# The gates of a pair's slots as float32r products of high and low parts, summed by VectorE

## The edit

The gates get a second form, `gq_parts`: the float32r rounding of each gate and, beside it, what the rounding left. The gate product takes `sel` as float32r and this two-column block, so each kind (H, L) fills two columns of PSUM. ScalarE's copy of the gates is dropped; VectorE adds the two columns with a reduction from PSUM into `gs` at the end of turn 10, ahead of the next selection, and raises a new semaphore, `gs_ready`. ScalarE waits for it before it scales the output of H, and TensorE before the first second product of each expert. The two new VectorE operations that form `gq_parts` run once.

```diff
--- before.py
+++ after.py
@@ -337,6 +337,7 @@
         lgT = carve(14864, S)
         RAW6 = 15392
         router_w = carve(17440, KT, NE)
+        gq_parts = over("gq_parts", 17504, NT * NE * 2).rearrange("p (t e a) -> p t e a", t=NT, a=2)
 
         yLh, yLl = (nc.alloc_sbuf_tensor_at(name, [P, D], F32R, offset=xT_at + 4 * (2 * NF * LIGHT + at))[:]
                     for name, at in (("yLh", -2 * D), ("yLl", -D)))
@@ -514,6 +515,7 @@
         yL_lo = sem("yL_lo")
         selT_psum = sem("selT_psum")
         selT_ready = sem("selT_ready")
+        gs_ready = sem("gs_ready")
         spread = sem("spread")
         last_half = sem("last_half")
         with_low_out = sem("with_low_out")
@@ -1160,8 +1162,7 @@
                 def selections_turned(i):
 
                     act.wait_ge(selT_psum, nth(p, i))
-                    nc.scalar.activation(selT.rearrange("p e s -> p (e s)"), pb[:, 2, :], ACT.Copy)
-                    nc.scalar.activation(gs, pb[:, 5, 0:2], ACT.Copy).then_inc(selT_ready, 1)
+                    nc.scalar.activation(selT.rearrange("p e s -> p (e s)"), pb[:, 2, :], ACT.Copy).then_inc(selT_ready, 1)
 
                 def light_silu(i, j):
 
@@ -1215,7 +1216,7 @@
                         if 1 <= u <= NF // 2:
                             hidden_hi(i, u - 1)
                         if u == UNITS - 1:
-                            act.wait_ge(selT_ready, nth(p, i))
+                            act.wait_ge(gs_ready, nth(p, i))
                             act.wait_ge(w_used, unit_end(p, "H", i, u))
                             nc.scalar.activation(yHh.rearrange("p (a c) -> p a c", a=2), pb[:, 1:3, :], ACT.Copy,
                                                  scale=gs[:, 0:1]).then_inc(yH_hi, 1)
@@ -1748,8 +1749,8 @@
                     for e, kind in enumerate("HL"):
                         q = column(kind, i)
                         for t in range(NT):
-                            mm = nc.tensor.matmul(pb[:, 5, e:e + 1], sel[:, t, e * P:(e + 1) * P].bitcast(F32),
-                                                  gq[:, t, q:q + 1], start=(t == 0), stop=(t == NT - 1))
+                            mm = nc.tensor.matmul(pb[:, 5, 2 * e:2 * e + 2], sel[:, t, e * P:(e + 1) * P],
+                                                  gq_parts[:, t, q, :], start=(t == 0), stop=(t == NT - 1))
                     mm.then_inc(selT_psum, 1)
 
                 def spread_outputs(i, t):
@@ -1821,6 +1822,7 @@
                         else:
                             pe.wait_ge(lsum_ready, pair_no(p, i, NF // 2 - 2))
                         pe.wait_ge(selT_ready, nth(p, i))
+                        pe.wait_ge(gs_ready, nth(p, i))
                     if kind == "H" and c < WHOLE2:
                         pe.wait_ge(hT_hi, full_no(p, i, c))
                     elif kind == "H":
@@ -2585,7 +2587,10 @@
                     ins = V.tensor_scalar(lg[:, t, :], lg[:, t, :], g12[:, 1, t:t + 1], None, ALU.mult)
                 link(ins)
                 link(V.tensor_tensor(gates, oh, lg, ALU.add))
-                in_order(gq, gates).then_inc(gates_ok, 1)
+                link(in_order(gq, gates))
+                link(V.tensor_copy(gq_parts[:, :, :, 0], gq))
+                V.tensor_tensor(gq_parts[:, :, :, 1], gq, gq_parts[:, :, :, 0].bitcast(F32),
+                                ALU.subtract).then_inc(gates_ok, 1)
 
             def experts(p):
                 w = par_("ffn_w", 1)
@@ -2689,8 +2694,11 @@
                         i, u = full
                         if u in (5, 7) and i:
                             add_outputs(i - 1, (u - 5) // 2)
+                        if u == 10:
+                            dve.wait_ge(selT_psum, nth(p, i))
+                            V.tensor_reduce(gs, pb[:, 5, 0:4].rearrange("p (e a) -> p e a", a=2), AX.X,
+                                            ALU.add).then_inc(gs_ready, 1)
                         if u == 10 and i < PAIRS_E - 1:
-                            dve.wait_ge(selT_psum, nth(p, i))
                             select_pair(p, i + 1)
                         if u in (15, 18) and i < PAIRS_E - 1:
                             gathered_lo(i + 1, (u - 15) // 3)
```

## What the kernel has to compute

```python
logits = (xt @ router_w).astype(jnp.float32)
top_logit, top_idx = lax.top_k(logits, TOP_K)
gates = jax.nn.softmax(top_logit, axis=-1)
...
xb = xt[slot_tok].reshape(n_blk, MOE_BLOCK, d)
yb = lax.map(expert_group, (xb, blk_expert)).reshape(cap, d)   # swiglu(x_blk, w1[e], w2[e])
yb = yb * slot_gate[:, None].astype(yb.dtype)
y = jnp.zeros_like(xt).at[slot_tok].add(yb)
```

## Baseline

| what | before |
|---|---|
| median time, 3 runs | 1389.28 us |
| profiled execution: time / span | 1388.94 us / 1386.9 us |
| TensorE products, busy of the span | 1362.8 us (98%) |
| VectorE, busy of the span | 1131.5 us (82%) |
| ScalarE, busy of the span | 925.4 us (67%) |
| stretch 740 to 900 us (experts): TensorE / VectorE / ScalarE busy | 160.00 / 157.71 / 135.73 us of 160.00 |
| the same stretch: granted clock, loads | 1.00, 420 GB/s |
| stretch 1060 to 1220 us (experts): TensorE / VectorE / ScalarE busy | 160.00 / 157.39 / 133.50 us of 160.00 |
| gate products (L1751), 4 pairs | 32 records, median 250 ns |
| ScalarE copies of the gates (L1164) | 4, median 166 ns |

### Profiler output for the unedited kernel

The page is one execution under the profiler, slowest core; times in us unless marked ns, Lnnn a source line. Parts: engine busy times, 40 slices in busy tenths (PEclk is TensorE's granted clock), DMA queues, the critical chain, the costliest instruction groups (busy, mean ns, idle before and its releaser), DMA issues.

```text
span 1386.9 us, 18850 instructions
## 1 busy us (share of the span) xinstructions
PE 1362.8 (98%) x7448; PEld 1147.1 (83%) x7448; DVE 1131.5 (82%) x1154; ACT 925.4 (67%) x973; POOL 52.3 (4%) x58
## 2 busy tenths in 40 slices
PE   7999999999999999999999999999999999999997
PEld 7999888888888998989877778877788777887775
DVE  7877755666654787865579999999999999999997
ACT  6756444555544664544468888888788878887785
POOL 0041000000000003100000000000000000000000
PEclk9999999999999999999999999999999999999999
DMA  8443453454555533354569999999999999999994
GB/s 306 157 147 121 139 169 114 156 182 182 186 202 173 200 128 116 122 182 152 182 247 388 422 420 422 422 419 404 409 420 422 419 398 419 420 422 419 404 417 167
DMA packets 54479, 388.35 MB, mean 280 GB/s; under 512 B 6000, under 2 KB 6256, under 8 KB 8176
## 3 DMA queue, kind: packets, MB, share of 16 engines
q1 hardware_dynamic: 53840, 384.98, 71.0%
q10 hardware_dynamic: 544, 2.10, 0.4%
HBM read 386.00 MB, written 1.05 MB: 279 GB/s over the span
## 4 chain that ended last, share of the span: by engine, by line
issue 49%; PE 48%; DVE 2%; DMA 0%; ACT 0%; POOL 0%; POOLq 0%; DVEq 0%
PE pb L1314 10%; PE pb L1316 10%; PE pb L1315 10%; PE pb L1617 5%; PE pb L1618 3%; PE pb L1462 1%; PE pb L1544 1%; PE pb L1564 1%; PE pb L1289 1%; PE pb L1620 1%; DVE xTb L2014 1%; DMA h<-in_x 0%; PE pb L1554 0%; PE pb L1521 0%; PE pb L1520 0%
## 5 line engine op out<-in xcount | busy, mean ns | idle before, releaser
L1965 DVE TENSOR_TENSOR wlo<-raw,whi 128x2048 fp32r<-128x2048 f32 (+1 forms) x101 | 226.0, 2247 | 107.8 <-ACT whi L782 107.4
L782 ACT ACTIVATE whi<-raw 128x2048 fp32r<-128x2048 f32 (+1 forms) x101 | 190.0, 1883 | 149.8 <-PE pb L1316 116.8
L852 ACT ACTIVATE whi<-raw 128x2048 fp32r<-128x2048 f32 x99 | 188.3, 1915 | 33.7 <-PE pb L1316 27.5
L2044 DVE TENSOR_TENSOR wlo<-raw,whi 128x2048 fp32r<-128x2048 f32 x81 | 183.2, 2279 | 2.3 <-ACT whi L852 2.0
L1314 PE MATMUL pb<-xTb,whi 128*128 128x256 f32 x384 | 110.0, 287 | 1.8 <-DVE xTb L2002 1.2
L1617 PE MATMUL pb<-xTb,whi 128*128 128x512 f32 x308 | 111.0, 399 | 0.3
L1315 PE MATMUL pb<-xTb,whi 128*128 128x256 f32 x384 | 108.6, 283 | 0.0
L1316 PE MATMUL pb<-xTb,wlo 128*128 128x256 f32 x384 | 108.6, 283 | 0.0
L1807 PE MATMUL pb<-whi,xg 128*128 128x512 f32 x264 | 106.3, 403 | 0.0
L2044 DVE TENSOR_TENSOR kvXr<-kvX,whi 128x2048 fp32r<-128x2048 f32 x41 | 93.1, 2279 | 4.7 <-ACT whi L852 4.6
L852 ACT ACTIVATE whi<-arena 128x2048 fp32r<-128x2048 f32 x46 | 87.6, 1914 | 12.4 <-PE pb L1316 10.2
(11 more groups left out here) (465 smaller groups left out, 3474.8 us busy)
## 6 DMA issues: line engine op xcount, KB each, us to landing
raw<-in_ffn_w SPq DMA_DIRECT2D x179, 1024.0 KB, 8.0
raw<-in_lin_w SPq DMA_DIRECT2D x64, 1024.0 KB, 5.0
kvX<-in_ffn_w SPq DMA_DIRECT2D x60, 1024.0 KB, 8.2
arena<-in_ffn_w SPq DMA_DIRECT2D x58, 1024.0 KB, 8.3
raw<-in_lin_w SPq DMA_DIRECT2D x4, 536.0 KB, 5.4
arena<-in_mem ACTq DMA_DIRECT2D x2, 1024.0 KB, 7.4
h<-in_x SPq DMA_DIRECT2D x1, 1024.0 KB, 5.1
out<-xn SPq DMA_DIRECT2D x2, 512.0 KB, 3.1
```

What stands on the lines that cost most here:

```text
L782: nc.scalar.activation(whi[:, m % HRING, c], raw[:, m % RING, c], ACT.Copy).then_inc(hi_ready, 1)
L852: nc.scalar.activation(high_home(p, n), xraw_slots[slot], ACT.Copy).then_inc(hi_ready, 1)
L1965: V.tensor_tensor(wlo[:, m % RING, c], raw[:, m % RING, c], whi[:, m % HRING, c].bitcast(F32), ALU.subtract).then_inc(lo_ready, 1)
L2044: V.tensor_tensor(xlo_slots[slot], xraw_slots[slot], high_home(p, n).bitcast(F32), ALU.subtract).then_inc(lo_ready, 1)
```

## On the chip

The edit cost 2.6% of the run time.

The changed kernel takes 1425.13 us (median of 5 runs, 1424.12 to 1425.63) against 1389.28 us: 35.85 us or 2.6% slower, ratio 1.0257, 95% interval 1.0246 to 1.0269. The profiled execution took 1425.37 us, its span is 1423.2 us; before they were 1388.94 and 1386.9 us.

A forecast was written before the change was run, and what follows sets the result against it. The prediction took TensorE, never idle in the expert stage, as the bound. 1389.3 - 1.6 (products) + 28 (stalls) + 6 (low clock) = 1421.7 us; it predicted 1421 us, range 1411 to 1430.

The forecast's parts named there:

- TensorE has no slack in the expert stage, so a wait there moves the end by its length: Expert stage: TensorE is never idle, so a wait adds its full length and work removed gives its time back.
- The stall is the distance between the two queues: Before the full expert's second product, TensorE waits for VectorE's late reduction: 27.1 us over four pairs, 28 us with signals.
- The clock falls in the stall and costs more: Behind each of the four stalls, a low-clock stretch of TensorE loses 1.5 us, about 6 us in all.
- The products save 0.4 us a pair: Gate products in the expert stage: four float32r records instead of eight, 0.4 us saved a pair, 1.6 us in all.
- The way to the other side: At TensorE's new wait, VectorE, relieved of waiting, arrives first; no stall, only shorter products, 1387.7 us; chance of faster 0.03.

The follow-up runs named there:

- run 7: Not a label of a run: in "may still run 7 us behind" it is a verb and a time, VectorE's lag of 7 us.

## Afterwards

### Why the prediction was right

The cause of the slowdown is one wait. The changed kernel makes TensorE wait, ahead of the full expert's first second product in each of the four pairs, for a sum that VectorE does at the end of its work for the turn before. With that wait taken from the full expert alone and all the rest of the change kept, the kernel took 1388.21 us; with it, 1425.13 us, inside the forecast range of 1411 to 1430 us. Below, the unit is the one weight chunk (eight records of TensorE) that stands right behind the wait.

- **TensorE has no slack in the expert stage, so a wait there moves the end by its length.** Right. TensorE was busy 160.00 of 160.00 us in the stretches before, and the terms read at the four places add up to 37.0 us; the spans differ by 36.3 us, because the profiled execution of the changed kernel reached the expert stage 0.7 us earlier. VectorE was nearly as full (157.71 us), and yet the added sum of 0.15 us a pair does not show: without the wait the kernel was 1.2 us faster than before.
- **The stall is the distance between the two queues.** Right. The forecast read from the trace of before where TensorE starts the unit (808.68 in the first pair) and when VectorE comes to the place of the new sum (815.25), found 6.5 to 7.4 us a pair and added 0.25 us for the sum and its signal: 28 us. Measured were 29.3 us, 7.2 to 7.7 us a pair, with 0.15 us for the sum and 0.2 us for its signal in each. The profile puts TensorE's idle time at 7.0 to 7.5 us a pair; with the sum moved ahead of two 2.28 us low parts of chunks in VectorE's queue and the wait unchanged, it was 1.4 to 1.5 us a pair and the kernel took 1393.23 us. VectorE came to the sum of the first pair at 814.31, over 16 us after the gate products that it adds had ended (797.38 + 0.58). The Trainium skill, page "TensorE: Matmul & The Clock Gate", section "Architectural detail: the array is 16× 32×32, not 1× 128×128", calls VectorE's queue strict FIFO. The trace agrees: the sum, ready for 16 us, was done in its place behind the low parts.
- **The clock falls in the stall and costs more.** Right in kind, too small in size: this is the term that was mis-sized. The forecast took 1.5 us a stall, 6 us in all, from a stretch in the routing stage at a mean clock of 0.63, which is not a stall. In the profiled executions of the other kernels that same stretch ran at 1.00 or at 0.50, so it was no steady ground for a price, and that the term came out within a factor of two is luck. The unit behind the stall took 5.31, 6.27, 6.46 and 5.19 us instead of 3.43 to 3.44, 9.5 us in all. It started at a granted clock of 0.50, the 1.2 GHz level, to which the clock had fallen while TensorE stood idle. With the stall filled by products that nobody reads, the clock stayed at 1.00, the unit took 3.54 us, and the kernel 1416.38 us, 8.75 us less than with TensorE idle. The Trainium skill, page "TensorE: Matmul & The Clock Gate", section "What's actually happening", says that the array's clock is throttled by default and that activity releases it. The trace agrees: in the first pair the clock was at 0.50 at the end of the idle time and, with TensorE at work again from 814.67, at 1.00 from 820 us on.
- **The products save 0.4 us a pair.** Right: four records instead of eight, 0.45 us a pair, 1.8 us in all by the rows. Without the wait the whole kernel came out 1.2 us faster than before (0.6 to 3.1).
- **The way to the other side: VectorE arrives first, and no stall appears.** It did not happen. The trace of before already had VectorE 6.5 to 7.4 us behind TensorE at that place in every pair, and the changed kernel shows the stall in every pair.

The sum of the forecast, 1421.7 us, missed the measured 1425.13 us by 3.4 us. By the rows the clock's term was 3.5 us short and the stall's 1.3 us, and the products gave back 0.2 us more: 4.6 us. Of this the earlier start of the expert stage took 0.7 us off, and 0.5 us lies between the difference of the two profiled spans (36.3 us) and that of the medians (35.85 us).

### What to carry to other kernels

When a step moves from one engine to another, look up in the trace where the new engine stands in its queue at the moment the consumer needs the result: an engine that is busy 98% of the time and keeps everyone fed may still run 7 us behind, and a small operation at the end of its turn inherits that lag. A wait belongs in front of the first instruction that needs the value or the bank, here the light expert's second product and the scaling of the output, not in front of everything that shares the code path. Price a stall of TensorE in two parts, the idle time and the low clock of the work behind it, here 29.3 and 9.5 us. The second part came only with the long stalls: with TensorE idle 1.4 to 1.5 us a pair the clock stayed at 1.00.

### What the runs showed of the hardware

- When TensorE had been idle 7.0 to 7.5 us, the next unit started at a clock of 0.50, and its extra time varied between 1.8 and 3.0 us from pair to pair; when it had been idle 1.4 to 1.5 us, in the kernel with the sum moved forward, the clock stayed at 1.00 and the unit took 3.51 us.
- The clock also dipped in the routing stage, with TensorE busy throughout, in some executions and not in others: its mean in 722 to 726 us was 1.00 in three of the six profiled executions, 0.63 in one and 0.50 in two, and the expert stage began up to 3.2 us later where it was low (799.8 against 796.6 us). What brings it on is not shown. A difference of 1 to 3 us between two single executions can come from there.
- A float32 product of one column left two weight loads and two product records, and a float32r product of two columns left one of each, at nearly the same spacing of records: 0.10 us (798.19 to 799.00 for eight) and 0.11 us (797.38 to 797.82 for four). No run has a float32r product of one column, so what the second column costs by itself is not shown.
- The profile called the long stalls "issue" and put the short ones down to an operation two before the real one in VectorE's queue; the true releaser had to be found from the times.
